# The shift of a norm moves from a GpSimd add into a one-row product in PSUM

### What is the reference?

```python
def rmsnorm(x, g):
    y = x * rsqrt(mean(x * x, axis=-1, keepdims=True) + EPS)
    return y * g

def modulate(h, shift, scale):
    return h * (1.0 + scale) + shift

hc = modulate(rmsnorm(ctx, g_pre_mix), csh1, csc1)   # 256 tokens,  then hc @ w_in
hx = modulate(rmsnorm(x, g_pre_mix), sh1, sc1)       # 1024 tokens, then hx @ w_in
...
hx = modulate(rmsnorm(x, g_pre_ffn), sh2, sc2)       # 1024 tokens, then hx @ w_up
```

### What does the change do?

In tiles with a shift, GpSimd's add is gone, and VectorE's scaled tile goes to TensorE at once. Each 128x128 block is turned by a product with the identity (not by a transpose), and a second product, of one row of the shift (as the weights) with one row of 128 ones, adds the shift to the same place in PSUM. Tiles without a shift, and the four finished tiles of norm2, are turned as before.

```diff
@@ stage_norm_turn, VectorE
                 nc.vector.scalar_tensor_tensor(out=rows_of(t), in0=src, scalar=stat[:, 0, t:t + 1], in1=gain,
-                                               op0=ALU.mult, op1=ALU.mult
-                                               ).then_inc(normed if shift is None else scaled, 1)
+                                               op0=ALU.mult, op1=ALU.mult).then_inc(normed, 1)
@@ GpSimd
-        @s.b.gpsimd
-        def _(pool):
-            for t, (_, _, shift, _, _) in list(enumerate(tiles))[ready:]:
-                if shift is not None:
-                    pool.wait_ge(scaled, t - ready + 1)
-                    nc.gpsimd.tensor_tensor(rows_of(t), rows_of(t), shift, ALU.add).then_inc(normed, 1)
@@ TensorE
+                shift = tiles[t][2] if t >= ready else None
                 for k in range(KD):
-                    ins = nc.tensor.transpose(ps[:, 2 * (t % 4) + k // 4, (k % 4) * P:(k % 4 + 1) * P],
-                                              rows_of(t)[:, k * P:(k + 1) * P], core.mask(M_ID))
+                    out, block = ps[:, 2 * (t % 4) + k // 4, (k % 4) * P:(k % 4 + 1) * P], slice(k * P, (k + 1) * P)
+                    if shift is None:
+                        ins = nc.tensor.transpose(out, rows_of(t)[:, block], core.mask(M_ID))
+                    else:
+                        nc.tensor.matmul(out, rows_of(t)[:, block], core.mask(M_ID), start=True, stop=False)
+                        ins = nc.tensor.matmul(out, shift[0:1, block], core.ones[0:1, :], start=False, stop=True)
                 ins.then_inc(turned, 1)
```

More of the change, by code:

```diff
@@ L369, in stage_norm_turn @@
     with Stage(core, name) as s:
-        rows_in, squares, root_in, rooted, inverse, scaled, normed, turned = s.sems(
-            "rows_in", "squares", "root_in", "rooted", "inverse", "scaled", "normed", "turned")
+        rows_in, squares, root_in, rooted, inverse, normed, turned = s.sems(
+            "rows_in", "squares", "root_in", "rooted", "inverse", "normed", "turned")
         stored = [s.sem(f"stored{j}") for j in range(SLOTS)]
```

### Where does the old version spend its time?

How to read it: one execution, slowest core, us unless ns; L and a number is a source line. 1 busy time by engine, 2 the same in 40 slices (tenths; PEclk the granted TensorE clock), 3 DMA queues, 4 the chain that set the end, 5 groups by cost and what they waited for, 6 DMA issues and landing times. The chain is left out here.

```text
span 3582.0 us, 57636 instructions
## 1 busy us (share of the span) xinstructions
PE 3091.3 (86%) x24419; PEld 2425.2 (68%) x24419; DVE 2071.9 (58%) x2567; ACT 1325.3 (37%) x1763; POOL 331.9 (9%) x231
## 2 busy tenths in 40 slices
PE   6899957699999899787988888867999956999995
PEld 2687645588888788564666666756666745888884
DVE  4443365666666444436467676676211357888885
ACT  2211233411111233337334243443210225777774
POOL 2000011100000000201021111110000000212210
PEclk7999878799999999899998989888999978999997
DMA  4442003211111332201102020102210446999996
GB/s 173 159 159 65 24 18 125 88 47 47 47 47 47 129 106 100 83 6 61 36 2 69 2 70 2 52 2 68 76 35 23 147 183 237 393 400 394 396 394 224
DMA packets 220245, 424.23 MB, mean 118 GB/s; under 512 B 13362, under 2 KB 122884, under 8 KB 219780
## 3 DMA queue, kind: packets, MB, share of 16 engines
q1 hardware_dynamic: 214418, 401.56, 31.2%
q0 software_dynamic: 4608, 16.78, 1.8%
q10 hardware_dynamic: 1013, 2.86, 0.2%
HBM read 387.62 MB, written 33.55 MB: 118 GB/s over the span
## 5 line engine op out<-in xcount | busy, mean ns | idle before, releaser
L213 DVE TENSOR_TENSOR w_exp_low<-w_exp,w_exp_high 128x2048 fp32r<-128x2048 f32 x192 | 437.6, 2290 | 54.1 <-ACT w_exp_high L208 53.9
L208 ACT ACTIVATE w_exp_high<-w_exp 128x2048 fp32r<-128x2048 f32 x192 | 368.0, 1920 | 123.0 <-PE psum L221 123.0
L219 PE MATMUL psum<-ffn_high,w_high 128*128 128x512 f32 x704 | 275.0, 391 | 7.5 <-DVE w_low L213 7.5
L221 PE MATMUL psum<-ffn_high,w_low 128*128 128x512 f32 x704 | 274.8, 390 | 0.0
L220 PE MATMUL psum<-ffn_low,w_high 128*128 128x512 f32 x704 | 274.8, 390 | 0.0
L1513 DVE SCALAR_TENSOR_TENSOR ffn_hidden<-u_padded,param_columns,ffn_hidden 128x1024 f32 (+1 forms) x176 | 225.9, 1284 | 21.1 <-DVE ffn_hidden L1509 1.6
L219 PE MATMUL psum<-w_exp_high,x_turned_high 128*128 128x512 f32 x512 | 202.7, 396 | 7.0 <-DVE w_exp_low L213 7.0
L221 PE MATMUL psum<-w_exp_high,x_turned_low 128*128 128x512 f32 x512 | 200.1, 391 | 0.0
L220 PE MATMUL psum<-w_exp_low,x_turned_high 128*128 128x512 f32 x512 | 199.7, 390 | 0.0
L2492 DVE COPY inverse<-psum 64x512 f32<-64x512 f32 x192 | 121.9, 636 | 74.9 <-PE psum L2315 58.9
L2428 ACT ACTIVATE inverse<-psum 64x512 f32<-64x512 f32 x192 | 106.9, 557 | 141.3 <-PE psum L2315 108.5
(11 more groups left out here) (518 smaller groups left out, 7502.3 us busy)
## 6 DMA issues: line engine op xcount, KB each, us to landing
w_exp<-in_exp_w_gate SPq DMA_DIRECT2D x32, 2048.0 KB, 10.7
w_exp<-in_exp_w_up SPq DMA_DIRECT2D x32, 2048.0 KB, 10.4
w_exp<-in_exp_w_down SPq DMA_DIRECT2D x32, 2048.0 KB, 10.9
w_raw<-in_w_up SPq DMA_DIRECT2D x44, 512.0 KB, 3.7
ffn_down_ring<-in_w_down SPq DMA_DIRECT2D x44, 512.0 KB, 3.5
ada_weights_late<-in_w_ada SPq DMA_DIRECT2D x16, 1024.0 KB, 6.3
mix_out_ring<-in_w_out SPq DMA_DIRECT2D x32, 512.0 KB, 4.0
mixers_hT<-hidden SPq DMA_DIRECT2D x4, 4096.0 KB, 14.0
```

What stands on the lines that cost most here:

```text
L208: return nc.scalar.activation(out, src, ACT.Copy, scale=scale)
L213: return nc.vector.tensor_tensor(out, src, high.bitcast(F32), ALU.subtract)
L219: nc.tensor.matmul(out, left[0], right[0], start=start, stop=False)
L221: return nc.tensor.matmul(out, left[1], right[0], start=False, stop=stop)
```

### What were the times without the change?

| | before |
|---|---|
| time, median of 3 executions | 3580.71 us (3579.16 to 3585.72) |
| profiled execution, its own time | 3583.78 us |
| span of the profiled execution | 3582.0 us |
| TensorE busy | 3091.3 us (86%) |
| VectorE busy | 2071.9 us (58%) |
| ScalarE busy | 1325.3 us (37%) |
| GpSimd busy | 331.9 us (9%) |

### What did the forecast say?

The prediction took a serial VectorE and GpSimd loop to bound norm1, then VectorE's 2.58 us a tile. Gains of 6, 3 and 2 us, less about 0.5 us for the slow start, gave 3570 us, range 3564 to 3579.

### What happened to the run time?

Run time went up by 3.0%.

| | before | after |
|---|---|---|
| time, median of 4 executions | 3581.05 us (3579.16 to 3585.72) | 3689.37 us (3680.59 to 3693.69) |
| ratio, 95% interval | | 1.0295 (1.0279 to 1.031) |
| profiled execution, its own time and span | 3583.78, 3582.0 us | 3691.74, 3690.0 us |

A forecast was written before the change was run, and what follows sets the result against it.

The forecast's parts named there:

- What bounded the stage before: norm1: a non-overlapping VectorE and GpSimd loop made a tile cost about 3.5 us; without the add, VectorE's own period is 2.58 us.
- The forecast's 11 us for this gain: norm1 and norm2: 6 us from shorter periods, 3 us from first and last tile's adds, 2 us from norm2.
- The price of a product: TensorE in norm1 and norm2: a full 128x128 product takes 16.4/128 = 0.13 us, no dearer than a transpose.
- The forecast's half-clock sum: TensorE per tile: about 4.4 products in a microsecond at half clock, so 16 take some 3.6 us, like the old loop.
- A one-row product at the same price as its neighbour: TensorE's shift products: each one-row product was taken at a full product's price, 0.13 us.
- The clock: TensorE from norm1's start: unbroken products raise the granted clock from 0.50 to 1.00 after a tile or two, and it stays.
- The rival: norm1 and norm2: clock stays 0.50, one-row products cost more, over 4 us a tile, 5 us growth, 3586 us; slower: chance 0.06.

### Why was the prediction wrong?

**The main cause.** The change puts products of one row between products of 128 rows, and at each such switch TensorE no longer loads weights behind the product ahead. At half clock a product then costs 0.72 us in place of 0.43 us. And the clock stays at half: in norm1, the first of the two norm stages with a shift, for all 115 us, and in norm2, the second, from the fourth microsecond of these products on. Sixteen products take 11.57 us a tile, where the loop of VectorE and GpSimd before took 3.51 us; 14 tiles (ten in norm1, four in norm2) of about 8 us more are the 108 us. The number that shows it: with the one-row product replaced by one over 128 rows (the spread shift times 1/128), same count and same order, norm1 took 47.0 us in place of 123.9 us and the kernel 3589.7 us in place of 3689.4 us.

Per tile of norm1 the way from 3.51 to 11.57 us goes so. Sixteen products without a switch at full clock are 3.57 us (measured with all of 128 rows). With the switch they are 16 x 0.416 = 6.7 us at full clock, by the rate at which norm2 began. The half clock brings that to 11.57 us. So about 3.1 us a tile are the switch and 4.9 us the clock; the split depends on the order in which they are taken, since the switch is also part of what holds the clock down.

**What bounded the stage before: right.** The forecast read a loop of GpSimd's add and a VectorE scaling slowed by it, and 2.58 us a tile without it. With the transposes kept and the shift left out, norm1 ran at 2.59 us a tile, the scaling back at 1.28 us from 2.22, and the kernel took 0.9946 (0.9929 to 0.9963) of the time before. The Trainium skill, "SBUF — State Buffer", section "SBUF: two separate sides", says that VectorE and GpSimd share a port pair which one of them holds for a whole instruction while the other is blocked; the trace agrees, with 1.28 us for the scaling alone and 2.22 us where it had to outlast GpSimd's add. The forecast's 11 us for this gain was 15 us by the stage lengths.

**The price of a product: this is the step that failed first.** The forecast divided 16.4 us by 128 and took 0.13 us for a full product. Those 128 were records, and a float32 product is two records: the line that the row came from issues 64 products (8 steps of 2 x 4), so 0.26 us each. Sixteen at 0.22 to 0.26 us are 3.6 to 4.1 us at full clock, no less than the old loop. With this alone the forecast would have been "no change or slower", before any word on the clock: the run with the shift product over 128 rows, which had this price and neither of the two troubles below, took 3.1 us more than before in the two stages. (The forecast's half-clock sum, 4.4 products a microsecond and 3.6 us for sixteen, does not follow from its own 1.97 us for eight either; that gives 4.1 and 3.9 us.) The Trainium skill, "FP8 and Floating Point Precision", section "TensorE Precision Notes", says that a true float32 product takes four passes through the array, and the trace shows two records where it shows one for a transpose. The trace agrees with the four passes: 0.43 us at half clock is 512 columns at 1.2 GHz, for a product of 128 columns.

**A one-row product at the same price as its neighbour: right alone, wrong in the mix.** The forecast took a one-row product at the price of a full one. In groups of eight that holds: behind one of its own kind, either cost 0.223 us at full clock and 0.427 us at half. In turn they cost 0.42 and 0.72 us, with 64 rows just as with one. I took the price across without asking whether the neighbours matter. The row of the full products that I had read has such neighbours, and its mean hid them: each of its eight groups of sixteen records comes behind products of 64 rows, and the first load starts with its product, 0.20 us after the record before, where the others follow after 0.11 us. (Those products also wait for a semaphore, so that trace alone would not have settled it.) From the timeline of the kernel before:

```profile
490.10 0.19 PEld L1103 LDWEIGHTS psum<-v_chunk,scores 128*128 128x128 f32 x1
490.11 0.38 PE L1103 MATMUL psum<-v_chunk,scores 128*128 128x128 f32 x1
```

The Trainium skill, "TensorE: Matmul & The Clock Gate", Part 2, says that weight loads are pulled ahead of running products when the row groups don't conflict or the load goes to the background buffer, and that a load's time goes by its columns and not its rows. The trace agrees with the second (at half clock a one-row load took 283 or 333 ns, one of 128 rows 288 or 333 ns). On the first it shows only the effect, not the reason: the load starts with its product after a switch of rows, and, at half clock, 0.21 us before it without one.

**The clock: wrong.** The forecast was that unbroken products would lift it after the first tile or two, as 32 transposes had. It stayed at 0.50 for the 115 us of unbroken products, and in norm2 it fell from 1.00 within 4 us of them. Busy time was the wrong sign to go by. Eight identity products a tile with gaps held full clock; sixteen unbroken ones, half of them of one row and in groups, had it for only some 16 us of norm1's 60; the same with 128 rows held it from the end of the first tile on.

**The rival: right way, too small.** The forecast's way to the other side, half clock and a dearer one-row product, is what happened, but it gave 3586 us. Its 4 us a tile still rested on the transpose's price (1.97 us for eight); the measured tile took 11.57 us.

What stays open: whether the switch alone, with all products near 128 rows, would hold the clock down. With 64 rows it stayed at half in norm1, which began at half, and stayed full in norm2, which began full, so that stream lies between the two. No run here had a switch without fewer rows. Open too is why a load is not pulled ahead over a switch.

### What carries over to other kernels?

Before pricing a product by a group's busy time, compare the count of its records with the products that the code issues; a float32 product is two records, and eight transposes turned into sixteen float32 products were four times the records. Don't put products of different row counts in turn: give the small one all 128 rows, which costs no more time here. Keeping them in groups cut most of the loss but left 26.5 us of it in the two stages, by the clock, and in the form tried here the sums in PSUM were not those of the changed kernel. And a TensorE that is always busy can still be at half clock, so look at the granted clock of the stretch and at how many rows its products have.

### What did the runs show of the hardware?

- A switch between products of 128 rows and of 1 or 64 rows cost 0.19 us at full clock and 0.30 us at half, by the weight load that was no longer hidden. Behind one of its own kind a one-row product cost the same as one of 128 rows, 0.223 us at full clock and 0.427 us at half.
- The same stream (128 and 64 rows in turn) ran at 0.50 for over 100 us in norm1, where it began at 0.50, and at 1.00 for all its 27 us in norm2, where it began at 1.00.
- Transposes lifted the clock from 0.50 to 1.00 as norm2 began, within some 4 us. The Trainium skill, "TensorE: Matmul & The Clock Gate", Part 4, says that the full clock does not engage for transposes; here TensorE ran nothing else before it rose, and the measurement decides.
- A VectorE scaling took 1.28 us without GpSimd at work and 2.20 to 2.98 us where it overlapped GpSimd's add.
- A group of eight float32 products of 128x128 at full clock took 1.98 us where it stood behind a group of another row count, and 1.79 us (74.53 to 76.32) behind one of the same: the first product of the group pays the switch, the other seven start 0.223 us apart in both.
